# Four instruction orders in a two-block transformer kernel: low halves of merged pairs, a split in linear attention, a split and a low half in cross attention

### What does this kernel compute?

```python
# first block, both layers: four branches, gated, merged and projected
merged = jnp.zeros_like(x)
for i, (o, w) in enumerate(zip((o_swa, o_rwkv, o_fox, o_dsa), w_rows)):
    merged = merged + gates[:, :, i] * (o @ w)
return merged @ w_out

# second block, layer 1: gated linear attention
proj = h @ w_in
q, k, v, r = jnp.split(proj, [qk_w, 2 * qk_w, 2 * qk_w + v_w], axis=-1)
log_a = jax.nn.log_sigmoid(((h @ w_g1) @ w_g2 + b_g).astype(jnp.float32)) / GLA_TAU
...

# second block, both layers: cross attention to 256 memory tokens, 4 heads of 256
s = jnp.einsum('bqhd,bkhd->bhqk', q, k, preferred_element_type=jnp.float32) * (X_HEAD_DIM ** -0.5)
p = jax.nn.softmax(s, axis=-1).astype(v.dtype)
o = jnp.einsum('bhqk,bkhd->bqhd', p, v).reshape(B, S, D_MODEL)
return o @ w_out
```

### What was edited?

Four orders are altered; no instruction is added or taken away.

- Mixer, VectorE: where the first unit of the output product gets its low half, the low halves of the first two merged pairs come before it instead of behind it.
- Linear attention, ScalarE: the split of unit 5 (`ahead(u0 + 4)`) stands before the wait for the gate's product, and so before the gate's chain (bias, Abs, Exp, Ln), instead of behind it.
- Cross attention, ScalarE: in steps 1 and 3 the split stands behind the copies of the turned probabilities and of the context instead of ahead of them.
- Cross attention, VectorE: in step 7 the low half of output pair 1 stands ahead of the scores' scaling of unit 7 and the normalising of unit 6 instead of behind them.

```diff
@@ ScalarE, xa @@
                     if i in (1, 3):
                         values_out(i // 2)
-                        ahead(u0 + 5 + i // 2)
                     if 2 <= i < 10:
                         pt_out(n0 + i - 2, units[i - 2])
                     if i >= 3:
                         ctx_out(n0 + i - 3, units[i - 3])
+                    if i in (1, 3):
+                        ahead(u0 + 5 + i // 2)
                     if i in (4, 6, 8, 10):
                         p = i // 2 - 2
                         ot_high([PAIRS[p]], n0 + 2 * p + 2)
@@ ScalarE, gla @@
+                ahead(u0 + 4)
                 act.wait_ge(sem("gla_psum"), 2)
                 for h in range(4):
                     last = av(GB[:, h * S:(h + 1) * S], half(2 + h // 2)[:, h % 2, :], ACT.Identity, bias=col("b_g", h))
@@ ScalarE, gla @@
                 for i in range(4, 12):
-                    ahead(u0 + i)
+                    if i > 4:
+                        ahead(u0 + i)
                     if i < 8:
                         feat_out("gla", i, 2 * (i - 4))
@@ VectorE, mix @@
                     for c in range(2):
-                        if u > gates + N_GATES:
-                            low(u + 1)
                         if u == gates + N_GATES + 5:
                             mrg_low(0)
                             mrg_low(1)
+                        if u > gates + N_GATES:
+                            low(u + 1)
@@ VectorE, xa @@
                 for i in range(11):
+                    if i == 7:
+                        ot_low(stage, 1, [PAIRS[1]], dst=OT8L)
                     if i < 8:
                         scaled(n0 + i, units[i])
                     if 1 <= i < 9:
                         normalised(n0 + i - 1, units[i - 1])
                     if i in (2, 4, 8):
                         low(u0 + {2: 6, 4: 7, 8: 8}[i])
-                    if i in (5, 7, 9, 10):
-                        p = {5: 0, 7: 1, 9: 2, 10: 3}[i]
+                    if i in (5, 9, 10):
+                        p = {5: 0, 9: 2, 10: 3}[i]
                         ot_low(stage, p, [PAIRS[p]], dst=OT8L)
```

### What did one profiled run look like?

The page is one execution under the profiler, slowest core; times in us unless marked ns, Lnnn a source line. Parts: engine busy times, 40 slices in busy tenths (PEclk is TensorE's granted clock), DMA queues, the critical chain, the costliest instruction groups (busy, mean ns, idle before and its releaser), DMA issues.

```text
span 2290.4 us, 36708 instructions
## 1 busy us (share of the span) xinstructions
PE 2183.0 (95%) x14655; PEld 1918.6 (84%) x14655; DVE 1545.2 (67%) x2063; ACT 1244.5 (54%) x1789; POOL 53.4 (2%) x51
## 2 busy tenths in 40 slices
PE   7999989999999988999999998999899999998999
PEld 7988878888988867888888886988788889887887
DVE  4758677747758676676688887876477456565774
ACT  4526646545535644454467776566565355565652
POOL 0000030000000030000000000000000000000000
PEclk9999999999999988999999999999999999999999
DMA  7524357655424329667599996534366543443664
GB/s 244 149 65 129 120 170 193 184 199 150 144 73 131 108 97 245 189 183 200 175 321 337 333 337 213 180 129 150 108 177 190 188 143 129 147 148 108 186 184 146
DMA packets 426632, 400.98 MB, mean 175 GB/s; under 512 B 21056, under 2 KB 392000, under 8 KB 426352
## 3 DMA queue, kind: packets, MB, share of 16 engines
q1 hardware_dynamic: 424192, 391.39, 54.9%
q0 software_dynamic: 2288, 7.48, 1.0%
HBM read 397.76 MB, written 1.05 MB: 174 GB/s over the span
## 4 chain that ended last, share of the span: by engine, by line
PE 82%; DVE 10%; ACT 5%; issue 3%; DMA 1%; SPq 0%; DVEq 0%; ACTq 0%
PE bank L1359 15%; PE bank L985 13%; PE bank L1362 8%; PE bank L821 5%; PE bank L1527 4%; PE bank L1153 4%; PE bank L1441 4%; PE bank L1549 3%; PE bank L824 3%; DVE WL L2488 3%; PE bank L1530 2%; PE bank L1157 2%; PE bank L931 2%; ACT WH L1811 2%; PE bank L913 1%
## 5 line engine op out<-in xcount | busy, mean ns | idle before, releaser
L2488 DVE TENSOR_TENSOR WL<-RAW,WH 128x2048 fp32r<-128x2048 f32 (+1 forms) x290 | 657.4, 2269 | 358.6 <-ACT WH L1811 356.1
L1811 ACT ACTIVATE WH<-RAW 128x2048 fp32r<-128x2048 f32 (+1 forms) x290 | 547.8, 1889 | 167.6 <-PE bank L985 115.2
L1359 PE MATMUL bank<-XTB,WH 128*128 128x512 f32 x1312 | 330.2, 394 | 4.4 <-ACT WH L1811 4.4
L1359 PEld LDWEIGHTS bank<-XTB,WH 128*128 128x128 f32 x1312 | 237.1, 190 | 47.3 <-issue 4.8
L1362 PEld LDWEIGHTS bank<-XTB,WL 128*128 128x128 f32 x1248 | 170.2, 190 | 12.2
L1362 PE MATMUL bank<-XTB,WL 128*128 128x256 f32 x1248 | 174.0, 282 | 0.0
L1153 PE MATMUL bank<-XTB,WH 128*128 128x256 f32 x1024 | 146.0, 293 | 3.5 <-ACT WH L1811 2.2
L1153 PEld LDWEIGHTS bank<-XTB,WH 128*128 128x128 f32 x1024 | 132.1, 196 | 10.9 <-issue 3.7
L2117 ACT ACTIVATE WK<-bank 128x256 f32<-128x256 f32 x132 | 43.4, 381 | 149.5 <-PE bank L1362 135.1
L821 PE MATMUL bank<-XTB,WH 128*128 128x256 f32 x896 | 120.5, 288 | 3.3 <-ACT WH L1811 3.3
L821 PEld LDWEIGHTS bank<-XTB,WH 128*128 128x128 f32 x896 | 113.3, 194 | 6.0 <-ACT WH L1811 3.5
(11 more groups left out here) (549 smaller groups left out, 4043.6 us busy)
## 6 DMA issues: line engine op xcount, KB each, us to landing
RAW<-in_exp_w SPq DMA_DIRECT2D x144, 512.0 KB, 5.4
XRAW<-in_exp_w SPq DMA_DIRECT2D x112, 512.0 KB, 5.3
RAW<-in_w_in SPq DMA_DIRECT2D x106, 512.0 KB, 4.7
RAW<-in_ffn_w_gu SPq DMA_DIRECT2D x88, 512.0 KB, 5.0
RAW<-in_ffn_w SPq DMA_DIRECT2D x66, 512.0 KB, 4.4
RAW<-in_ffn_w_down SPq DMA_DIRECT2D x44, 512.0 KB, 4.1
RAW<-in_xa_w_kv SPq DMA_DIRECT2D x32, 512.0 KB, 4.5
RAW<-in_od_w_in SPq DMA_DIRECT2D x24, 512.0 KB, 4.3
```

Source lines behind the costliest of these rows:

```text
L1359: mm(dst[:, :], wh[:, k, e * P:(e + 1) * P], XTB[:, :, k, :], start=(k == 0), stop=False)
L1811: av(whi(u), raw(u), ACT.Copy).then_inc(sem("wh_ready"), 1)
L2488: v.tensor_tensor(wlo(u), raw(u), whi(u).bitcast(fp32), ALU.subtract).then_inc(sem("wl_ready"), 1)
```

### How fast was the old version?

| what | value |
|---|---|
| time, median of 3 runs | 2286.12 us (2285.44 to 2290.88) |
| the profiled execution: its own time, its span | 2292.18 us, 2290.4 us |
| TensorE (PE) busy | 2183.0 us, 95% |
| VectorE (DVE) busy | 1545.2 us, 67% |
| ScalarE (ACT) busy | 1244.5 us, 54% |
| chain that ended last | PE 82%, DVE 10%, ACT 5%, issue 3%, DMA 1% |
| mean granted TensorE clock | 0.983 of full |
| TensorE's idle time that a merged pair's low half (L2823) ended | 7.1 us, 2 times |
| TensorE's idle time that cross attention's low half (L2510) ended | 2.5 us, 2 times |

### What did the forecast say?

TensorE, busy 95% of the span with 82% of the chain of waits, was taken to set the end. Terms 4.6 + 2.0 + 4.0 + 2.5 = 13.1 us, less a tenth, gave 2274.5 us, range 2269 to 2281.

### What happened to the run time?

New time over old: 0.9940, so faster.

The kernel after takes 2276.41 us (median of 6 runs, 2274.44 to 2277.19) against 2290.30 us (6 runs, 2285.44 to 2294.01) for the kernel before on the same chips: a ratio of 0.9940, 95% interval 0.9927 to 0.9953. That is 13.7 us less (10.8 to 16.7). The profiled execution went from a span of 2290.4 us to one of 2274.8 us.

A forecast was written before the change was run, and what follows sets the result against it.

The forecast's parts named there:

- The merged pairs: Both mixer layers, before the output product: pairs first cut TensorE's idle time by 2.28 us, twice, plus 1.0 us faster matmuls, twice.
- the rate that was used: Mixer output product: 8 matmuls of the same shape took 2.12 us, so 16 need 4.24 us instead of 5.52.
- the way to no gain that the prediction named: Delayed gate chain and last two merged pairs open new waits as long as those removed; time stays near 2284 us.
- The split in linear attention: Unit 5: 3.35 us of idle time and slow matmuls go, 4.9 us; 0.9 given back, net 4.0 us.
- the moved low half: Cross attention, both layers: the 1.23 us idle time before the second output product goes, 2.5 us in all.
- the moved split: Cross attention: frees the probabilities' copy, but the next turn waits for a later one behind VectorE's unmoved low half: nothing.
- The deduction: Whole kernel: a tenth taken off the 13.1 us sum for waits that move elsewhere.
- the three terms: Gains forecast for merged pairs (4.6 + 2.0 us), linear attention (4.0 us) and cross attention (2.5 us).

### Why was the prediction right, and where its terms were off?

The main cause. The change takes 13.7 us off 2290.3 us because TensorE no longer stands idle for instructions that other engines had queued in the wrong order, and because its clock, which fell to half behind three of those idle times, stays up (granted clock over the next 6 us 0.72 of full before, 1.00 after). By the starts of TensorE's matmuls, which are the same list in both kernels, the five places touched gained 14.7 us in the two traces: 3.6 at the merge of each mixer layer, 4.5 in linear attention, 1.5 in each cross attention. Some 10.8 us of this are idle time that went and 4.9 us matmuls that run faster; 1.0 us was lost again at low halves of weights that now come late. Each order made alone gained the same at its place within 0.1 us, so none needs another.

The merged pairs. The prediction took 2.28 us off the idle time of 3.56 us in each layer and counted 1.0 us more for faster matmuls behind it, at the rate of the same matmuls elsewhere and without naming the clock. The idle time fell by 2.20 us, to 1.36 and 1.35 us. The 16 matmuls behind it took 3.92 instead of 5.52 us, 1.6 us less, where the rate that was used (8 in 2.12 us) allowed 1.3. With the idle time filled with matmuls whose results nobody reads and no order changed, the two merges gained 1.58 and 1.64 us, which is the clock's part by itself. So this term was mis-sized: 2.0 us for both layers where 3.2 were to be had. The weight's low half, now made behind the pairs, was done 0.8 us before it was read. But the last two merged pairs stand behind it on VectorE, and the rows have the high half of the last one 0.2 us later. ScalarE splits a later weight unit only behind that one, TensorE waits for that unit's low half, and 0.2 us a layer are lost. So the way to no gain that the prediction named, new waits for the last two merged pairs, is there, but small. With this order alone the kernel took 2284.9 instead of 2292.5 us, a ratio of 0.9965 (0.9952 to 0.9979).

The split in linear attention. The prediction saw both halves of it, 3.35 us of idle time before weight unit 5 and 1.59 us of slow matmuls behind it, and gave back 0.9 us for the low half of unit 6, queued behind VectorE's part of the gate's chain. Unit 5 gained 5.09 us, and the wait for that low half is 0.92 us; unit 6 lost 1.18 us in all, and 0.57 us were regained over unit 7, of which 0.31 us are a wait of before that is no longer there. Net 4.5 us instead of the 4.0 forecast. With this order alone the ratio was 0.9974 (0.9965 to 0.9984).

Cross attention. The prediction gave 2.5 us to the moved low half and nothing to the moved split, and the mechanism came out so. The low half alone gained 1.51 and 1.45 us in the two layers, 3.0 in all, 0.2 a layer more than the idle time of 1.23 us that was counted. The idle time counts from the modelled end of the matmul before; without the wait the product starts 0.25 us ahead of that end (2056.25 us, against 2055.44 + 1.06). The split alone gave a ratio of 1.0004 (0.9993 to 1.0016): TensorE's wait of 0.87 us went away and came back at the next two turns of the probabilities as 0.28 us and 0.6 us more, because the copy that the last of them wants follows a low half on VectorE that had not moved.

The deduction, and luck. From the sum of 13.1 us the prediction went down to 11.6 us for waits that would move elsewhere, some more than the tenth that it names (which leaves 11.8). Beyond the 0.92 us already counted, such waits cost 0.2 us in each merge; and a fall of the clock at the opening of the feed-forward stage behind the first mixer layer took 0.62 us. Each of the three terms was too small, 6.6 us against 7.3 measured, 4.0 against 4.5 and 2.5 against 3.0, and with the deduction that is why 11.6 us were forecast and 13.7 came (10.8 to 16.7). That the time of 2276.4 us lies only 1.9 us from the 2274.5 us forecast is partly luck, though it is well within the range of 2269 to 2281 us: the forecast started from 2286.1 us, the median of three runs, and six runs of the kernel before gave 2290.3 us. A start 4.2 us too low and a gain 2.1 us too small partly cancel.

The clock is what had to be shown. Each of the four traces with the old order of the merged pairs and nothing in the idle time has both merges behind 3.56 us of idle time, and a granted clock of 0.72 of full over the next 6 us; both traces with the new order, and the one with the idle time filled, have 1.00 there. In linear attention the same holds for the split: four traces with the old order fell, two with the new and the filled one did not. Filling the idle time starts neither the products nor unit 5 earlier, so what it gained, 4.1 us at the three places by the starts of matmuls and a ratio of 0.9976 (0.9965 to 0.9986) in all, is not the order's.

The Trainium skill, "TensorE: Matmul & The Clock Gate", section "HAM oscillation — how this bites in real kernels", describes matmuls that start at the lower clock because TensorE waited ahead of them, and advises an order of the loop that keeps its clock up. By that rule the clock's part goes when the long wait goes; the traces agree, with 16 matmuls of 128x512 in 5.52 us behind 3.56 us of idle time, in 3.92 us behind 1.36 us, and in 3.96 us where other matmuls filled the wait.

### What carries over to other kernels?

On an engine that runs its list in order, put first what the busiest engine waits for next, and behind it what that engine will only read later: here a 2.29 us instruction gave way to 0.7 us ones and was still ready in time, and what stood behind it cost 0.2 us of the 3.8 us that the product had gained. Price an idle time of TensorE with the matmuls behind it as well: compare their length with that of the same matmuls elsewhere, since the fall of the clock added some 1.6 us to 3.35 or 3.56 us of idle time. And follow each wait that is removed to the next one on the same chain: where that hangs on another engine's unmoved instruction, as in cross attention, nothing is gained.

### What did the runs show of the hardware that was not expected?

A short burst of matmuls whose results nobody reads pays: 12 of 128x512 (2.9 us) in an idle time of 3.56 us made the 16 behind it take 3.96 instead of 5.52 us, and the kernel with three such bursts was faster by a ratio of 0.9976 (0.9965 to 0.9986).

Where the clock falls is not fixed for a program. In 27 runs of the kernel before its mean granted clock lay between 0.981 and 0.989 of full, and its time between 2284.75 and 2294.85 us. In its trace a stretch of the first mixer layer has a granted clock of 0.72 (193.60 to 199.60 us) where the kernel with only linear attention's split moved, which is equal up to there, has 1.00 (194.80 to 200.80 us). In one run unit 5 of linear attention, behind the same 3.35 us of idle time, had the lower level for all of the next 6 us and took 1.1 us longer there than in the trace of before (the run with only cross attention's low half moved; granted clock in the fourth column):

```profile
1882.50:1888.50 6.00, 5.97 (x28) 0.50 0.20 67
```

The Trainium skill, "TensorE: Matmul & The Clock Gate", section "Part 1: The HAM clock gate", gives TensorE two levels, 1.2 and 2.4 GHz; the rows agree, with 0.50 and 1.00 of full and 0.72 where a stretch holds both.

Left open: why the opening of the feed-forward stage behind the first mixer layer lost the clock in both traces with the new order of the merged pairs and in none of the five others, one of which had no fall at the merge either. It costs 0.6 us, and no run was spent on it. That it belongs to the order is not shown. The opening of the second mixer layer has the same two idle times, 1.04 and 1.05 us; there two traces with the old order, the kernel before and the one with only cross attention's low half moved, have the fall, and the other five do not. In the kernel before:

```profile
529.10:535.10 6.00, 4.95 (x27) 0.72 0.01 3
```

Against the kernel before, the kernel after gained 0.61 us at this opening, as much as it lost at the other, and either may be chance.
